# Order of the sixteen projection blocks in the gated mixer: all value blocks ahead of the gates

**Profiler page.** How to read it: one execution, slowest core, us unless ns; L and a number is a source line. 1 busy time by engine, 2 the same in 40 slices (tenths; PEclk the granted TensorE clock), 3 DMA queues, 4 the chain that set the end, 5 groups by cost and what they waited for, 6 DMA issues and landing times. The chain is left out here.

```text
span 4538.2 us, 52225 instructions
## 1 busy us (share of the span) xinstructions
PE 4105.5 (90%) x20335; PEld 2175.1 (48%) x20335; DVE 1742.0 (38%) x3175; ACT 1338.9 (30%) x2575; POOL 343.8 (8%) x392
## 2 busy tenths in 40 slices
PE   5899889978679998999999989687999998999998
PEld 2444444434357775444444434332555555555554
DVE  4499624634156665400101025523444442232232
ACT  2233223334245555500000000111555553222211
POOL 0000000000056661000000000000000000000000
PEclk7899999988889999999999999898999999999999
DMA  4122355164755543210101032230000003010110
GB/s 172 42 45 45 62 119 146 60 108 80 116 162 177 181 160 122 79 32 23 47 23 40 15 116 103 74 99 23 3 7 7 6 1 149 28 42 33 37 42 23
DMA packets 576599, 323.01 MB, mean 71 GB/s; under 512 B 417194, under 2 KB 525070, under 8 KB 572431
## 3 DMA queue, kind: packets, MB, share of 16 engines
q1 hardware_dynamic: 569393, 290.41, 23.7%
q0 software_dynamic: 7008, 29.89, 1.7%
HBM read 213.54 MB, written 106.70 MB: 71 GB/s over the span
## 5 line engine op out<-in xcount | busy, mean ns | idle before, releaser
L759 PE MATMUL bank<-uT,gla_inputs_W 128*128 128x512 f32 (+1 forms) x1280 | 520.3, 570 | 69.5 <-DMA gla_inputs_W<-in_w_in 69.5
L1630 PE MATMUL bank<-uT,merge_WG 128*128 128x512 f32 x1024 | 446.5, 595 | 9.6 <-DMA merge_WY<-in_w_b_out 9.6
L759 PEld LDWEIGHTS bank<-uT,gla_inputs_W 128*128 128x128 f32 x1280 | 256.1, 202 | 325.3 <-issue 237.0
L443 PE MATMUL bank<-uT,conv_W 128*128 128x512 f32 (+1 forms) x960 | 376.6, 554 | 2.6 <-DMA conv_W<-in_w_in 2.6
L2475 PE MATMUL bank<-out_W,out_xT 128*128 128x512 f32 x768 | 338.2, 597 | 5.1 <-DMA out_W<-in_w_in 5.1
L1630 PEld LDWEIGHTS bank<-uT,merge_WG 128*128 128x128 f32 x1024 | 195.6, 191 | 255.5 <-issue 245.1
L443 PEld LDWEIGHTS bank<-uT,conv_W 128*128 128x128 f32 x960 | 184.7, 193 | 191.3 <-issue 182.9
L2228 PE MATMUL bank<-kT,attn_qT 96*128 96x512 f32 (+3 forms) x640 | 250.1, 543 | 7.4 <-ACT kT L2285 6.8
L1662 DVE TENSOR_TENSOR merge_row<-bank,merge_sig 128x512 f32<-128x512 f32 x32 | 22.2, 692 | 607.0 <-PE bank L1635 607.0
L1765 PE MATMUL bank<-residual_W,residual_mT 128*128 128x512 f32 x512 | 224.8, 598 | 16.9 <-DMA residual_W<-in_w_out 16.9
L2475 PEld LDWEIGHTS bank<-out_W,out_xT 128*128 128x128 f32 x768 | 145.9, 192 | 182.4 <-issue 182.4
(11 more groups left out here) (370 smaller groups left out, 5572.6 us busy)
## 6 DMA issues: line engine op xcount, KB each, us to landing
scan_dq<-delta_qkv SPq DMA_DIRECT2D x36, 768.0 KB, 4.6
scan_gq<-gla_asks_keys_values SPq DMA_DIRECT2D x36, 768.0 KB, 5.9
gla_asks_keys_values<-gla_inputs_a SPq DMA_DIRECT2D x16, 1152.0 KB, 12.3
delta_qkv<-conv_y SPq DMA_DIRECT2D x12, 1152.0 KB, 9.9
constants_wm<-in_w_mod SPq DMA_DIRECT2D x8, 1536.0 KB, 9.0
gla_inputs_work<-delta_qkv SPq DMA_DIRECT2D x9, 1024.0 KB, 6.1
gla_inputs_q<-gla_queries SPq DMA_DIRECT2D x8, 1152.0 KB, 5.7
gla_asks_keys_values<-gla_inputs_b_ SPq DMA_DIRECT2D x8, 1152.0 KB, 18.9
```

Source lines behind the costliest of these rows:

```text
L443: mm = pe.matmul(bank[:, b, 0:n], W[:, s, k, :], uT[:, k, t0:t0 + n], start=(k == 0), stop=(k == KT - 1))
L759: mm = pe.matmul(bank[:, b, 0:n], W[:, s, k, :], uT[:, k, t0:t0 + n], start=(k == 0), stop=(k == KT - 1))
L1630: mm = pe.matmul(bank[:, q + br, :], WG[:, s, br, k, :], uT[:, k, t], start=(k == 0), stop=(k == KT - 1))
```

**Timings so far.**

| what | us |
| --- | --- |
| time, median of 3 runs (4540.05 to 4543.15) | 4540.08 |
| profiled execution: its own time / its span | 4539.8 / 4538.2 |
| TensorE matmul busy in the span | 4105.5 (90%) |
| VectorE / ScalarE busy in the span | 1742.0 / 1338.9 |
| L759, projections of this stage: first to last start | 593.9 to 1217.7 |
| L759: matmuls busy / idle before them, for DMA of `gla_inputs_W` | 520.3 / 69.5 |
| ScalarE L855 (first eviction of a gate): idle, for DMA of `gla_asks_keys_values`, 6 times, longest 19.2 | 114.5 |
| transfers into `gla_asks_keys_values` (1152 KB): issue to landing, from `gla_inputs_a` / from `gla_inputs_b_` | 12.3 / 18.9 |
| TensorE busy per 40 us, 720 to 880 / 880 to 1160 / 1160 to 1200 | 40.0 / 28.6 to 33.3 / 40.0 |

**Reference program.**

```python
b_q, b_f_fwd, b_f_bwd, b_i = ...                 # columns of u @ w_in, 512 each
f_logit = jnp.stack([b_f_fwd, b_f_bwd], axis=2)
f = lb + (1.0 - lb) * sigmoid(f_logit)
b_g = log(f)                                     # decay, per direction and head
b_k = (1.0 - lb) * sigmoid(-f_logit)             # key
b_q = silu(b_q) * B_DK ** -0.5                   # query, shared by both directions
b_i                                              # value, used as it is
# in the recurrence, chunk by chunk:
G = cumsum(b_g);  qg = q * exp(G);  kg = k * exp(-G)
```

**Change tried.** The list of blocks is put in another order: the value blocks of heads 2 and 3, which were blocks 14 and 15, become blocks 2 and 3; the queries move from 2 to 5 to 4 to 7, the gates from 6 to 13 to 8 to 15. What depends on the order (slots, counts of stores, waits) is worked out from the list.

```diff
-    kinds = ([("value", h) for h in range(HEADS // 2)] + [("query", h) for h in range(HEADS)]
-             + [("gate", n) for n in range(NH2)] + [("value", h) for h in range(HEADS // 2, HEADS)])
+    kinds = ([("value", h) for h in range(HEADS)] + [("query", h) for h in range(HEADS)]
+             + [("gate", n) for n in range(NH2)])
```

**Estimate beforehand.** TensorE was taken to bound the plain blocks and something else the gate blocks. 4540.1 + 9.3 (last stores released at 1230.8 in place of 1221.5) + 0.6 (early value stores) gave 4550 us, range 4545 to 4556.

**After the run.** New time over old: 1.0024, so close to no change.

The changed kernel takes 4549.0 us (median of 18 runs, 4546.1 to 4551.57) against 4537.58 us before (18 runs, 4535.28 to 4544.43). The ratio is 1.0024, with a 95% interval of 1.0016 to 1.0031: slower by 11.4 us, between 7 and 14. The prediction was 4550 us.

The account below looks back on a forecast made before the run.

Parts of the forecast that it names:

- Two blocks of 30.9 us push the gates back: At the first gate: two value blocks put ahead push its projection back by 2 x 30.9 = 61.8 us.
- 8.1 us of that are absorbed by VectorE, which was late before: At the first gate: VectorE came 8.1 us after the eviction before, so the gate starts only 53.7 us later.
- The gates keep their pace, since they run in a ring: Across eight gates: evictions wait 19.2 us for stores queued behind VectorE's product; 42.7 us each, last gate starting at 1211.8.
- The tail of the last gate lies bare: At the stage's end: the last gate's 19.0 us to its last product, covered by values before, is uncovered.
- The last stores cost the same: At the stage's end: the last two stores carry as many bytes as the value's two, released 9.3 us later.
- strongest way out: At the last gate's stores: with no weights or queries behind them they land some 7 us sooner, giving 4543 us.
- The early value stores cost a microsecond or so: Among the first blocks' key loads: four extra value stores may cost a microsecond or so, 0.6 us in the sum.

**Why the prediction was right.**

**The main cause.** The change puts the end of the last gate, a chain of 19 us without any projection beside it, at the end of the stage, and it delays the gates by more than it takes away behind them. Times here are counted from the stage's first transfer, and the stage ends with the first load of the scans; a gate's bound is VectorE's first multiplication on it. With all value blocks ahead of them the eight gates start 53.3 us later (their first bound comes 335.5 us into the stage, against 282.2), and putting nothing behind the gates takes only 44.4 us off the end. Before, the last gate's last product was ready at 1177.15 and the last value block's copy at 1221.54, 44.4 us later; after, the stage ends with the gate's product itself. The gates' own 298 us, from first to last bound, hardly moved (298.6 before, 298.1 after). 53.3 - 44.4 - 0.5 gives 8.4 us; the stage grew by 8.45, from 669.28 to 677.73 us.

**Two blocks of 30.9 us push the gates back.** Right: the first gate's last eviction ended 61.3 us later, counted from the stage's start (335.4 against 274.1); 61.8 was forecast.

**8.1 us of that are absorbed by VectorE, which was late before.** Right: before, its bound came 8.1 us after the end of the eviction, since it was still busy with the other mixer's inverses; after, it was idle for 39.2 us until the eviction.

**The gates keep their pace, since they run in a ring.** Right, and shown by taking it apart. A gate's eviction waits for the store of the gate two before it, and this store stood on SyncE's queue behind a wait for VectorE's product of the gate just before. The step from gate to gate was about 44 us. With only that wait, and the load of the queries that belongs to it, moved behind the store, a step fell to 30.9 us, TensorE was busy 200.0 of 200 us in the new order, and the kernel took 4467.97 us in the new order and 4454.70 in the old, in one execution each. After the change the queue went on 0.02 us after the product's end, and the stores behind the wait had had their data for 42 us. The page DMA: Bandwidth & Descriptors of the Trainium skill says in its section on the anatomy of one DMA, which follows a transfer issued by GpSimd, that any wait for a semaphore happens on the issuing sequencer before dispatch; the trace of this case, on SyncE's queue, agrees.

**The tail of the last gate lies bare.** Right: from its bound to its last product it took 19.0 us, as forecast, with TensorE idle from 1200 on. With three values ahead and a single one at the end, the tail is covered again: the stage is 14.3 us shorter than after the change, and the kernel took 4534.8 us, which the runs don't tell apart from the 4537.58 of before. With the gates last and the two values put right ahead of them the kernel took 4561.55 us, since the second gate then waits 18.9 us for a value's two stores, where it had waited 8.7 for a query's one. With the gates at TensorE's pace, by the moved wait, the new order was still 13.3 us slower than the old (one execution each), so the bare tail costs without the ring too.

**The last stores cost the same.** Right: from the moment when the last store's data were ready to the scans' first load 25.05 us passed before and 25.05 after. The forecast's strongest way out, that a gate's last stores might land 7 us sooner with no loads behind them, did not happen.

**The early value stores cost a microsecond or so.** This term, 0.6 us of the sum, was off, if by little: they cost nothing that shows. VectorE was ready for the first gate 296.3 us into the stage in place of 282.2, and with the two values moved from there to behind the queries it was ready at 283.6, so the stores did delay the other mixer's inverses. But VectorE then waited for 39.2 us anyway, and with the values moved the first gate began no sooner (335.8 us into the stage, 335.5 after the change).

**How near the number came.** That 4550 lies 1 us from the measured 4549.0 is partly luck. The forecast added 9.9 us to 4540.1, the median of the first three runs; the 18 runs of before have their median 2.5 us lower, and the medians differ by 11.4. In the profiled pair the stage grew by 8.45 us where 9.3, and 0.6 for the early stores, had been added up.

**What stays open.** The medians differ by 11.4 us and the stage in the two profiles by 8.45. The interval of the difference, 7 to 14 us, holds both. The profiled execution of before took 4539.8 us, 2.2 above its median, and that of after 4548.09, 0.9 below, which is the 3 us between the two figures; where in the kernel they arise can't be told from one profile of each. Three values ahead and one at the end was not run together with the moved wait.

**What to carry to other kernels.**

In a stage whose blocks differ in what follows the matmul, ask what is left to run beside the chain of the last block. Here a last block with a chain of 19 us lay bare, and one cheap block of 30.9 us behind it was enough to cover it; the others go ahead or behind by what they delay. Before counting on a busy TensorE, look whether the long blocks run at its pace at all: here eight of sixteen ran at that of a store queued behind a wait for something else, and moving the wait, with its load, behind that store brought some 80 us, seven times what the order of the blocks moved.

**What the runs showed that was not expected.**

The new order spares ten loads of ScalarE's function tables: its instructions fall from 2575 to 2565 and its busy time by 12.3 us, 1.28 us for each load being 12.8. A value's plain copy stands with the exponentials of the preparation where a query's SiLU had stood before, and there the table had been changed to and fro: eleven loads before (L844 and L903), one after. What they are worth in time no run shows apart.

A store of 1152 KB took about 0.5 us to issue on SyncE's queue when no other such store stood just ahead of it, and 8 to 10 us behind one: 0.51 against 8.03 us for the last gate's two stores after the change. What stood behind such a pair was slow to issue too: the weights of the last gate took 8.04 us to issue behind a pair and 0.38 us elsewhere, and TensorE waited 11.1 us for them.
